# Position rows by rounded products, shift and the first projection tiles in halves, and 147 own tokens a core

**Trace summary.** How to read it: one execution, slowest core, us unless ns; L and a number is a source line. 1 busy time by engine, 2 the same in 40 slices (tenths; PEclk the granted TensorE clock), 3 DMA queues, 4 the chain that set the end, 5 groups by cost and what they waited for, 6 DMA issues and landing times.

```text
span 464.9 us, 8004 instructions; the slowest of 8 cores (461.1 to 464.9 us)
## 1 busy us (share of the span) xinstructions
PE 453.6 (98%) x3356; PEld 426.0 (92%) x3356; DVE 222.6 (48%) x440; ACT 101.4 (22%) x217; POOL 21.9 (5%) x28
## 2 busy tenths in 40 slices
PE   8999999999999999999999999999999999999993
PEld 3468899999998999999988999999999999999993
DVE  2665999499873167511553413747622222211114
ACT  3711368321531100002400411011411111010000
POOL 3000003000020000012500000000000000000000
PEclk9979999999999999999999999999999999999997
DMA  8999903781882644429964788286999999950001
GB/s 205 334 341 333 319 34 76 294 271 48 254 296 76 256 180 176 143 74 296 349 258 146 242 250 263 97 296 218 311 340 325 313 330 345 372 183 1 1 1 52
DMA packets 29171, 101.17 MB, mean 218 GB/s; under 512 B 3392, under 2 KB 4560, under 8 KB 29136
## 3 DMA queue, kind: packets, MB, share of 16 engines
q1 hardware_dynamic: 27296, 98.51, 63.8%
q0 software_dynamic: 640, 1.62, 1.5%
q10 hardware_dynamic: 1200, 0.53, 0.4%
HBM read 99.51 MB, written 1.13 MB: 216 GB/s over the span
## 4 chain that ended last, share of the span: by engine, by line
PE 87%; DMA 4%; DVE 3%; ACT 3%; SPq 1%; issue 1%
PE bank L879 18%; PE bank L595 17%; PE bank L894 10%; PE bank L416 7%; PE bank L418 7%; PE bank L417 7%; DMA ada_first<-in_w_ada 4%; PE bank L557 4%; PE bank L837 3%; PE bank L707 3%; PE bank L675 2%; ACT h L928 2%; DVE h L1212 1%; SPq L473 1%; DVE x L1203 1%; PE bank L754 1%
## 5 line engine op out<-in xcount | busy, mean ns | idle before, releaser
L416 PE MATMUL bank<-wm_hi,h 128*128 128x256 f32 (+1 forms) x200 | 57.1, 286 | 0.6 <-ACT U L932 0.6
L418 PE MATMUL bank<-wm_hi,h 128*128 128x256 f32 (+1 forms) x200 | 56.7, 283 | 0.0
L417 PE MATMUL bank<-wm_lo,h 128*128 128x256 f32 (+1 forms) x200 | 56.6, 283 | 0.0
L595 PE MATMUL bank<-h_own,raw 128*128 128x148 f32 x320 | 42.0, 289 | 0.0
L595 PEld LDWEIGHTS bank<-h_own,raw 128*128 128x128 f32 x320 | 41.0, 190 | 0.7 <-issue 0.5
L1563 DVE TENSOR_TENSOR ab<-bank,rstd 128x149 f32<-128x149 f32 x44 | 13.5, 312 | 54.4 <-PE bank L879 54.4
L416 PEld LDWEIGHTS bank<-wm_hi,h 128*128 128x128 f32 x200 | 37.7, 189 | 1.1 <-issue 1.1
L417 PEld LDWEIGHTS bank<-wm_lo,h 128*128 128x128 f32 x200 | 37.6, 188 | 0.2 <-issue 0.2
L418 PEld LDWEIGHTS bank<-wm_hi,h 128*128 128x128 f32 x200 | 37.7, 189 | 0.0
L1183 DVE SCALAR_TENSOR_TENSOR acc<-raw,silu_c,acc 128x1024 f32<-128x1024 f32 x28 | 35.9, 1283 | 2.3
L416 PE MATMUL bank<-bk_hi,h 128*128 128x256 f32 x128 | 36.9, 289 | 0.0
(11 more groups left out here) (288 smaller groups left out, 782.5 us busy)
## 6 DMA issues: line engine op xcount, KB each, us to landing
raw<-in_w_stream SPq DMA_DIRECT2D x60, 512.0 KB, 6.8
raw<-in_w_ada SPq DMA_DIRECT2D x32, 512.0 KB, 6.6
raw_keys<-in_w_stream SPq DMA_DIRECT2D x24, 512.0 KB, 10.6
raw_ffn<-in_w_stream SPq DMA_DIRECT2D x18, 512.0 KB, 13.4
raw_own<-in_w_stream SPq DMA_DIRECT2D x12, 512.0 KB, 10.3
raw_late<-in_w_stream SPq DMA_DIRECT2D x12, 512.0 KB, 9.5
x<-in_xT SPq DMA_DIRECT2D x8, 512.0 KB, 12.3
ada_first<-in_w_ada SPq DMA_DIRECT2D x4, 1024.0 KB, 20.9
```

What stands on the lines that cost most here:

```text
L416: pe.matmul(out, a_hi, b_hi, start=start, stop=False)
L417: pe.matmul(out, a_hi, b_lo, start=False, stop=False)
L418: return pe.matmul(out, a_lo, b_hi, start=False, stop=stop)
L595: m = pe.matmul(local_bank(i)[:, 0:OWN], weight(i, k), rhs[:, k], start=k == 0, stop=k == KT - 1)
```

**Starting point.**

| what | value |
|---|---|
| three executions | 534.56, 466.79, 466.65 us |
| profiled execution: time; span of the slowest core (core 3) | 466.73 us; 464.9 us |
| spans of the 8 cores | 461.1 to 464.9 us |
| busy: TensorE, weight loads, VectorE, ScalarE | 98%, 92%, 48%, 22% |
| TensorE's warm-ups start | 1.47 us |
| x complete with positions (last addition ends) | 22.64 us |
| last sum of squares ends | 26.53 us |
| diagonal of the inverse roots ready | 31.69 us |
| scale in place (first of its links starts) | 42.93 us |
| shift in place | 54.9 us |
| first matmul of F | 55.95 us |
| last low part of h ready | 76.12 us |
| granted TensorE clock 25-30, 30-35, 35-40 us | 1.00, 0.51, 0.81 |

**Task.**

```python
xs = x_sample + grid_pos_embed(rows)      # sin/cos of the grid row, sin/cos of the column
mod = silu(c) @ w_ada + b_ada             # shift1, scale1, gate1, shift2, scale2, gate2
h = rms_norm(x, g0) * (1 + scale1) + shift1
z = h @ w_in                              # F, P, q, k, v, o, gates, merge
y = (sig(gF) * A(zF) + sig(gP) * B(zP) + sig(gC) * C(q, k, v, o)) @ w_out
x = x + gate1 * rms_norm(y, g1)           # A: 2-D DFT, B: pooling, C: chunkwise mLSTM, both ways
h = rms_norm(x, g2) * (1 + scale2) + shift2
x = x + gate2 * rms_norm((silu(h @ w_a) * (h @ w_b)) @ w_ffn_out, g3)
```

**Modification.** The position table of grid rows, one entry for every four tokens, is replaced by a table of 16 rows (sine and cosine) beside a 0/1 map from rows to tokens. ScalarE rounds it for the fast format, VectorE makes the low part, and TensorE multiplies the parts with the map into banks, from which VectorE adds them to the first four tiles of x. The own slice becomes 147 tokens. The warm-up matmuls ahead of the first sums go from 8 to 10, and those around shift's turn go. Shift is turned, added and used in halves of four channel tiles, and the first two token tiles of F are multiplied in halves in the same order.

```diff
-OWN = 2 * -(-T // (2 * LAT_CORES))
+OWN = -(-T // LAT_CORES)
...
+KEEP = 10
 FOLDS = 2
-ADA_STEP = [n + 1 - sum(b <= n for b in ADA_DIRECT) + FOLDS * max(0, n // KT - 2) for n in range(6 * KT)]
+SPLIT_STEP = 2 * KT - 1
+ADA_STEP = [n + 1 - sum(b <= n for b in ADA_DIRECT) + (n >= SPLIT_STEP) + FOLDS * max(0, n // KT - 2) for n in range(6 * KT)]
...
-MOD_LINKS = (2, 1, 2, 1, 2, 2)
-MOD_READ = [sum(MOD_LINKS[:j]) + 1 for j in range(6)]
+MOD_LINKS = (2, 2, 2, 1, 2, 2)
+MOD_READ = [sum(MOD_LINKS[:j]) + 1 + (j == 1) for j in range(6)]
...
-        pos_g = sb(s, "pos_g", [P, KT // 2, POS_G])
+        pos_rows = sb(s, "pos_rows", [32 + GRID_H, D // 2 + T])
+        pos_parts = sb(s, "pos_parts", [32 + GRID_H, D // 2 + T], F32R)
         pos_w = sb(s, "pos_w", [P, KT // 2, GRID_W])
...
+        def split_count(part, k):
+
+            if part < 2:
+                return KT * (k // (KT // 2)) + KT // 2 * part + k % (KT // 2) + 1
+            return KT * part + k + 1
+
+        def turned(j):
+
+            return j + 1 + (j >= 1)
+
+        def shift_part(half):
+
+            return ps[:, 4 + half, 0:KT // 2 * WIDE].rearrange("p (k n) -> p k n", n=WIDE)
...
-                    sp.dma_start(pos_g[:], k_pos[:, 0:KT // 2 * POS_G]).then_inc(s_pos, 16)
+                    sp.dma_start(pos_rows[:], k_rows).then_inc(s_pos, 16)
                 elif k == KT // 2:
-                    sp.dma_start(pos_w[:], k_pos[:, KT // 2 * POS_G:]).then_inc(s_posw, 16)
+                    sp.dma_start(pos_w[:], k_pos).then_inc(s_posw, 16)
                 sp.dma_start(x[:, k], xT[:, k]).then_inc(s_x[k], 16)
...
+            def shift_turn():
+
+                for half in range(2):
+                    pe.wait_ge(s_ada, ADA_STEP[SPLIT_STEP] - 1 + half)
+                    for c in range(KT // 2):
+                        pe.matmul(shift_part(half)[:, c], acc_of(1)[:, ktile(KT // 2 * half + c)], ones[:, 0:WIDE], start=False,
+                                  stop=False)
+                    pe.matmul(shift_part(half)[:, :, 0], ones, gi_pad[:, 0, 0:KT // 2], start=False, stop=True).then_inc(s_modmm, 1)
...
-                pe.matmul(bank[5 if j else 3], ones, gi_pad[:].rearrange("p m r -> p (m r)"), start=True, stop=False)
+                if j == 0:
+                    pe.matmul(bank[3], ones, gi_pad[:].rearrange("p m r -> p (m r)"), start=True, stop=False)
+                else:
+                    for half in range(2):
+                        pe.matmul(ps[:, 4 + half, 0:KT // 2 * WIDE], ones, gi_pad[:, 0:NT // 2].rearrange("p m r -> p (m r)"),
+                                  start=True, stop=False)
...
-            def tokens_by(m, out, b_hi, b_lo, done, first=False):
-
-                for k in range(KT):
+            def tokens_by(m, out, b_hi, b_lo, done, first=False, k_tiles=range(KT)):
+
+                for k in k_tiles:
                     if first and m in PIECE_AT:
-                        pe.wait_ge(s_hhi, KT * PIECE_AT.index(m) + k + 1)
-                        pe.wait_ge(s_hlo, KT * PIECE_AT.index(m) + k + 1)
+                        pe.wait_ge(s_hhi, split_count(PIECE_AT.index(m), k))
+                        pe.wait_ge(s_hlo, split_count(PIECE_AT.index(m), k))
...
+            def grid_rows(k):
+
+                if k >= 2:
+                    pe.wait_ge(s_xadd, k - 1)
+                for half in range(2):
+                    m = pe.matmul(bank[4 + 2 * (k % 2) + half], pos_parts[:, ktile(k)],
+                                  pos_parts[:, D // 2 + half * HALF:D // 2 + (half + 1) * HALF], start=True, stop=True)
+                m.then_inc(s_rowmm, 1)
+
             pe.wait_ge(s_ones, 3)
-            keep_up(8)
+            keep_up(KEEP)
+            pe.wait_ge(s_posr, 2)
+            grid_rows(0)
+            grid_rows(1)
             turn_open(0)
             for k in range(KT):
+                if 1 <= k <= 2:
+                    grid_rows(k + 1)
                 sum_squares(k)
...
-            keep_up(1)
-            mod_turn(1)
-            keep_up(2)
+            shift_turn()
 
 
             pe.wait_ge(s_movhi, 2)
             pe.wait_ge(s_movlo, 2)
-            for m in range(NT):
-                tokens_by(m, f_bank(m)[:, 0:FW + NG], wm_hi[:, :, 0:FW + NG], wm_lo[:, :, 0:FW + NG], s_fmm, first=True)
+            def f_tile(m, k_tiles=range(KT)):
+
+                tokens_by(m, f_bank(m)[:, 0:FW + NG], wm_hi[:, :, 0:FW + NG], wm_lo[:, :, 0:FW + NG],
+                          s_fmm if KT - 1 in k_tiles else None, first=True, k_tiles=k_tiles)
+
+            for half in (range(KT // 2), range(KT // 2, KT)):
+                for m in range(2):
+                    f_tile(m, half)
+            for m in range(2, NT):
+                f_tile(m)
...
+            def grid_parts(act):
+
+                act.wait_ge(s_pos, 16)
+                act.activation(pos_parts[:], pos_rows[:], ACT.Copy).then_inc(s_posr, 1)
...
-            def h_high(part):
+            def h_high(part, k_tiles=range(KT)):
 
                 t = PIECES[part]
-                for k in range(KT):
+                for k in k_tiles:
+                    if part == 0 and k % (KT // 2) == 0:
+                        act.wait_ge(s_mod, MOD_DONE[0] + 1 + 2 * k // KT)
                     act.wait_ge(s_xn, part * KT + k + 1)
                     act.activation(h[:, k, 0, t], x[:, k, t], ACT.Identity, bias=mod[:, 0, k:k + 1]).then_inc(s_hhi, 1)
...
             act.activation(silu_wide, last(silu_c[:], WIDE), ACT.Copy).then_inc(s_silu, 1)
+            grid_parts(act)
             act.wait_ge(s_set, 1)
             load_sqrt_table(act)
...
             act.wait_ge(s_wg, 16)
             act.activation(wm_hi[:, :, FW:FW + NG], wg[:], ACT.Copy).then_inc(s_movhi, 1)
+            for part in range(2):
+                h_high(part, range(KT // 2))
             moving_high(1)
-            act.wait_ge(s_mod, MOD_DONE[1])
-            h_high(0)
-            for part in range(1, len(PIECES)):
+            for part in range(2):
+                h_high(part, range(KT // 2, KT))
+            for part in range(2, len(PIECES)):
                 h_high(part)
...
+            def shift(half):
+
+                k = slice(KT // 2 * half, KT // 2 * (half + 1))
+                dve.wait_ge(s_modmm, turned(0) + 1 + half)
+                mod_link(dve.tensor_tensor(mod[:, 0, k], shift_part(half)[:, :, 0], vec[:, V_BADA + k.start:V_BADA + k.stop],
+                                           ALU.add))
...
+                elif n == SPLIT_STEP:
+                    dve.wait_ge(s_ada, ADA_STEP[n] - 2)
+                    for half in (slice(0, HALF), slice(HALF, D)):
+                        dve.scalar_tensor_tensor(to[:, half], raw_of(("ada", n))[:, half], silu_c[:, k:k + 1], to[:, half],
+                                                 ALU.mult, ALU.add).then_inc(s_ada, 1)
...
+            second = slice(32, 32 + GRID_H)
+            dve.wait_ge(s_pos, 16)
+            dve.wait_ge(s_posr, 1)
+            dve.tensor_tensor(pos_parts[second, 0:D // 2], pos_rows[second, 0:D // 2], pos_parts[second, 0:D // 2].bitcast(F32),
+                              ALU.subtract).then_inc(s_posr, 1)
             for n in range(2):
                 for side in range(2):
                     m = dve.memset(halves[n * (P // 2):(n + 1) * (P // 2), side], float(n == side))
             m.then_inc(s_ones, 1)
             for k in range(KT):
                 dve.wait_ge(s_x[k], 16)
-                dve.wait_ge(s_pos if k < KT // 2 else s_posw, 16)
                 if k < KT // 2:
-                    grid = (P, T // 4, 4)
-                    place = pos_g[:, k].unsqueeze(2).broadcast_to(grid)
+                    dve.wait_ge(s_rowmm, k + 1)
+                    tokens = x[:, k].rearrange("p (a b) -> p a b", b=HALF)
+                    place = ps[:, 4 + 2 * (k % 2):6 + 2 * (k % 2)]
                 else:
-                    grid = (P, GRID_H, GRID_W)
-                    place = pos_w[:, k - KT // 2].unsqueeze(1).broadcast_to(grid)
-                tokens = x[:, k].rearrange("p (a b) -> p a b", b=grid[2])
+                    dve.wait_ge(s_posw, 16)
+                    tokens = x[:, k].rearrange("p (a b) -> p a b", b=GRID_W)
+                    place = pos_w[:, k - KT // 2].unsqueeze(1).broadcast_to((P, GRID_H, GRID_W))
                 dve.tensor_tensor(tokens, tokens, place, ALU.add).then_inc(s_xadd, 1)
...
-            x_norm(2, range(KT // 2, KT - 1))
+            x_norm(2, range(KT // 2, KT - 2))
+            shift(0)
+            h_low(0, range(KT // 2))
+            shift(1)
+            h_low(1, range(KT // 2))
             moving_low(1)
-            modulation(1)
-            x_norm(2, range(KT - 1, KT))
-            h_low(0)
-            h_low(1)
+            for part in range(2):
+                h_low(part, range(KT // 2, KT))
+            x_norm(2, range(KT - 2, KT))
             h_low(2)
...
-    place = [np.zeros((KT // 2, P, n), np.float32) for n in (POS_G, GRID_W)]
```

(37 more changed lines are left out.)

**Effect.** New time over old: 1.0373, so slower.

| | before | after |
|---|---|---|
| median | 467.61 us | 485.14 us (483.43 to 486.51) |
| ratio, 95% interval | | 1.0373 (1.0346 to 1.0400) |
| profiled execution: span of the slowest core | 464.9 us (core 3) | 481.6 us (core 4) |
| spans of the 8 cores | 461.1 to 464.9 us | 475.0 to 481.6 us |
| first addition to x starts | 8.29 us | 24.05 us |

The kernel became 3.7% slower; the time lies above the forecast of 478.0 us and its range of 470.5 to 482.5. All of the loss lies ahead of scale: from there to the end of the span the slowest cores took 421.97 us before (464.9 - 42.93) and 421.71 after (481.6 - 59.89). Comparisons use the undisturbed executions alone; where a median holds others, the ratio is what counts.

What follows compares the result with a forecast made beforehand. The first 80 us were taken as a chain across engines, then back-to-back matmuls passing a late start to the end: 466.8 + 12.0 + 1.0 - 1.6 = 478.2, predicted as 478.0 us, range 470.5 to 482.5.

Steps and rivals of the forecast that it cites:

- The main cause: Kernel start: warm-ups wait behind vectors, copy and subtraction, starting near 12.1 instead of 1.47 us; x's first addition near 23.
- a clock that holds: TensorE ahead of scale: if the clock no longer falls, some time comes back and scale is turned 12.0 us later.
- a second fall: Before the diagonal: a second clock fall would add 3 us instead; no separate chance given.
- The last sum of squares: Ahead of scale: spread rows wait in turn for additions and sums of 1.78 us each; end near 41.5 instead of 26.5.
- The halves: Shift's turn: first half 1.5 us earlier, but VectorE waits for ScalarE's first h and rounding; h ends about 1.0 us later.
- The slice: Own-token matmuls, 209 us: one column of 148 less gives 1.4 us, with the smaller own-token stages 1.6 us off.
- The way to a smaller loss: Kernel start: less position data lands the vectors some 4 us sooner and the halves gain, giving 472 us; no separate chance.

**Why the prediction was right in direction and too small.**

**The main cause, called rightly.** I said that TensorE's warm-up matmuls would now wait for a small tile that VectorE clears behind the subtraction of the position parts, which waits for ScalarE's copy, which stands behind the vectors and two silu operations, and that x's first addition would wait for the warm-ups. So it was: they started at 12.67 us instead of 1.47, and x got its first addition at 24.05 instead of 8.29. With the small tile cleared first and nothing else changed the kernel took 475.7 instead of 485.1 us (ratio to the kernel before 1.0148 instead of 1.0373). With the grid rows' new path taken out, the halves and 147 tokens kept, it took 468.65, no different from the 468.69 of the kernel before beside it. So the grid rows, with their two more warm-ups, cost all of the 3.7%, and the warm-ups' place 9.45 us of the 17.5 by the medians. Copying the parts before the vectors are waited for as well, with 4 warm-ups, brought the ratio to the kernel before from 1.0148 to 1.0082.

**The step that failed: a clock that holds.** I took it that the clock would no longer fall ahead of scale. For that I let scale move by 3.0 us less than the last sum of squares, 12.0 instead of 15.0. It moved by 17.0 (42.93 to 59.89). Of the 5.0 us missed, 3.1 lie in the last sum and 1.9 between the diagonal and scale: 11.2 us before (42.93 - 31.69) less 3.0 is 8.2, and the trace has 10.1 (59.89 - 49.79). The clock fell twice on the slowest core, and that makes 3.4 us of the 5.0: the first sum of squares took 3.68 us, the spread (the four matmuls that bring the inverse roots from the diagonal to all partitions) 3.29 and the 32 matmuls behind it 4.10, where core 1, on which the clock held, has 1.98, 1.98 and 3.68. So instead of 3.0 us given back there were 3.4 to pay. The fall that I had read in the kernel before belonged to its slowest core alone: there the spread took 3.73 us, on the seven other cores 1.98. After the change it took 3.07 to 3.61 us on seven of eight cores. Core 5 shows both; TensorE before:

```profile
26.65 3.79 PE L557 MATMUL bank<-raw_keys,ada_first 128*128 128x64 f32 x32 [0.86 <-DMA ada_first<-in_w_ada]
30.99 1.98 PE L607 MATMUL bank<-diag,ones 128*128 128x512 f32 x4 [0.55 <-DVE diag L1319]
```

and after:

```profile
41.34 3.68 PE L588 MATMUL bank<-raw_keys,ada_first 128*128 128x64 f32 x32
46.70 3.61 PE L652 MATMUL bank<-diag,ones 128*128 128x512 f32 x4 [1.68 <-DVE diag L1397]
```

Before, the 32 matmuls waited for their weights, and the diagonal was nearly ready when they ended: 0.55 us of idle time. After, the weights had landed, the 32 ran right behind the sums, and TensorE was idle for 1.68 us before the diagonal: a longer wait, and behind it a clock that fell. The length of the wait does not settle it, as the clock held on core 1 after 1.69 us; why it fell on seven cores stays open. I had named a second fall as the way to a worse end (3 us more), but not as the likely case. The Trainium skill (TensorE: Matmul & The Clock Gate, What's actually happening) says that the throttled clock is the default and activity releases it; the trace of the slowest core agrees, with 0.66 granted in the stretches with or behind 0.95 and 1.68 us of idle time and 1.00 in dense ones.

**The last sum of squares, mis-sized by 3.1 us.** I put its end at 41.5 us and it came at 44.64. 1.7 us of that is the first of the two falls: TensorE was idle for 0.95 us before the first sum, which then took 3.68 us where the next took 1.98. Another 1.0 us is x's first addition, at 24.05 instead of 23: the vectors were read at 9.22 us, where I had taken 8.61 from another core, and the warm-ups ended at 23.3 instead of 22.5. The last 0.4 was not taken apart.

**The halves, right in sign and too large.** I said that h would end 1.0 us later relative to scale. It ended 33.63 us after scale (93.52 - 59.89) instead of 33.19 (76.12 - 42.93), 0.44 later: shift's first half came 1.75 us earlier behind scale (10.05 instead of 11.80 us), but VectorE then waited 0.5 us for ScalarE's first h and 0.5 us for the second moving tile.

**The slice, mis-sized.** I counted 1.6 us for one column of 148. With 147 own tokens alone the ratio was 0.9988 (0.9970 to 1.0006), about 0.56 us, not clear of zero. From 149 to 148 columns most of the feed-forward layer's first half became 1.05 us shorter; from 148 to 147 its second half became 0.01 of 45.09 us shorter.

**The way to a smaller loss did not come.** I thought that the vectors might land some 4 us sooner. On cores 1, 3, 5 and 7 ScalarE did read them at 6.12 to 6.69 us instead of 8.40 to 8.91. On the other four it was 8.75 to 9.22 (7.34 to 9.78 before), and the slowest core, which sets the time, is one of these.

**What to carry to other kernels.**

Work that keeps an engine warm has semaphores of its own: when an instruction is put ahead of another on an in-order engine, ask who waits for what now stands behind it. Here four short clears that stood behind one subtraction made up over half of a loss of 17.5 us. Before a sum counts on the end of a clock fall, look the fall up on all cores. A change that lets an engine run ahead of its next input makes an idle gap in which the clock can fall anew, as it did after the change on seven of eight cores.

**What the hardware showed that was not expected.**

The cost of a four-byte matmul did not fall by column. With one own token less and nothing else changed, going from 149 to 148 columns took 1.05 us off 86.11 in most of the feed-forward layer's first half, 1.2% for 0.7% of the columns. Going from 148 to 147 took nothing off its second half (45.09 and 45.08 us), nor off the stretch from the first own-slice projections to the feed-forward layer (116.09 and 116.04). Columns that count in pairs would fit both; no other size was run, so this is not shown. The Trainium skill (TensorE: Matmul & The Clock Gate, Back-to-back issue gap) gives the gap of matmuls taken by themselves at the full clock as N / 2.4 + 2.5 ns for N columns, which falls with every column. For the 148th this trace, of four-byte matmuls in a stream with weight loads, differs, and the measurement decides.

How early the vectors land differs from core to core, and in the changed kernel this sets when the warm-ups begin: in one execution ScalarE read them at 6.12 us on cores 3 and 7 and at 9.22 on core 4, and the warm-ups began at 9.56 us and at 12.67.
